# Two half-height matmuls for one in the memory projections of a two-layer decoder

## The diff under test

In chunks 4 to 15 and 66 to 79, 26 in all, each matmul becomes two: rows 0 to 63 on the upper half of the array and rows 64 to 127 on the lower half, each into a bank of its own. A chunk fills four banks, so that alternate chunks use banks 0 to 3 and 4 to 7, and VectorE sums four 256-column parts for each output. Chunks 0 to 3, 64 and 65 stay whole. As the halves share banks with other work, TensorE waits ahead of the first loop until x's 16 transposed blocks are in SBUF and chunk 3 is taken out, ahead of the second until the statistics are read and chunk 65 is taken out, and in chunk 16 until chunk 15 is taken out before it writes to bank 7.

```diff
+            def halves_chunk(c, parity, mode):
+                for p in range(NP):
+                    if p == 0:
+                        pe.wait_ge(evac_done, c + 1)
+                    pe.wait_ge(lo_ready, c * 4 + (p + 5))
+                    still, move = (wpair, ypair) if mode == "T" else (ypair, wpair)
+                    for k in range(KP * p, KP * (p + 1)):
+                        for part, a in ((0, 0), (1, S)):
+                            for j in range(2):
+                                for h in range(2):
+                                    rows = slice(h * P // 2, (h + 1) * P // 2)
+                                    moving = move[rows, k].rearrange("p h n -> p (h n)") if part == 0 else move[rows, k, 0]
+                                    last = mm(ps[:, 4 * parity + 2 * j + h, a:2 * S], still[rows, k, part, j * P:(j + 1) * P],
+                                              moving, start=(k == 0 and part == 0), stop=(k == KT - 1 and part == 1),
+                                              tile_position=(h * P // 2, 0))
+                    last.then_inc(piece_done, 1)
...
-            def kv(c0, first=0, ready=None):
+            def kv(c0, first):
+                pe.wait_ge(evac_done, c0 + 2 * first + 2)
                 with pe.Fori(first, 4, 1) as it:
                     for j in range(2):
-                        chunk(it * 2 + (c0 + j), j, ypair, "T", ready if j == 0 else None)
+                        halves_chunk(it * 2 + (c0 + j), j, "T")
                 with pe.Fori(4, 8, 1) as it:
                     for j in range(2):
-                        chunk(it * 2 + (c0 + j), j, ypair, "N")
+                        halves_chunk(it * 2 + (c0 + j), j, "N")
...
+            pe.wait_ge(xpair_ready, 8)
             kv(C_KV0, first=2)
 
             for c in range(C_POOL, C_GATE):
-                chunk(c, c % 2, xpair, "T", hooks=((3, lambda: spread_sums(2, (xpair_ready, 8))),) if c == C_POOL else ())
+                chunk(c, c % 2, xpair, "T", hooks=((3, lambda: pe.wait_ge(evac_done, C_POOL + 2)), (3, lambda: spread_sums(2, (xpair_ready, 8)))) if c == C_POOL else ())
...
             chunk(C_KV1 + 1, 1, ypair, "T")
+            pe.wait_ge(s["rs_raw"], 4)
             kv(C_KV1, first=1)
...
+            def take_halves(c, parity, dst):
+
+                dve.wait_ge(piece_done, c * 4 + 8)
+                strips = ps[:, 4 * parity:4 * parity + 4, :].rearrange("p a n -> p (a n)")
+                v.tensor_reduce(dst, strips.rearrange("p (j g n) -> p j n g", j=2, g=4), AX.X, ALU.add).then_inc(evac_done, 1)
+                dve.wait_ge(evac_done, c + 3)
```

More of the change, by code:

```diff
@@ L866, in transposed_lo, with keys @@
                     last.then_inc(done, 1)
-            def keys(c0, it, j):
+            def keys(c0, it, j, evacuate=take):
                 def work():
-                    take(it * 2 + (c0 + j), j, tmp[:, j])
+                    evacuate(it * 2 + (c0 + j), j, tmp[:, j])
                     v.tensor_tensor(xkT[:, bass.ds(it * 4 + 2 * j, 2), :], tmp[:, j], mrs_row2, ALU.mult).then_inc(s["mem_keys"], 1)
@@ L876, in kv @@
                     for j in range(2):
-                        slot(it * 2 + (c0 + j), ((END, keys(c0, it, j)),))
+                        slot(it * 2 + (c0 + j), ((END, keys(c0, it, j, take_halves)),))
                 with dve.Fori(0, 4, 1) as it:
@@ L880, in values @@
                         def values():
-                            take(it * 2 + (c0 + 8 + j), j, tmp[:, j])
+                            take_halves(it * 2 + (c0 + 8 + j), j, tmp[:, j])
                             v.tensor_tensor(xv[:, :, bass.ds(it * (2 * CH) + j * CH, CH)], tmp[:, j], mrs_col2,
```

## The program it belongs to

```python
def rms_norm(x, g):
    xf = x.astype(jnp.float32)
    y = xf * lax.rsqrt(jnp.mean(xf * xf, axis=-1, keepdims=True) + EPS)
    return (y * g.astype(jnp.float32)).astype(x.dtype)

def cross_attention(h, m, wq, wkv, wo):
    ...
    q = (h @ wq).reshape(B, S, XA_HEADS, XA_HEAD_DIM)
    k, v = jnp.split(m @ wkv, 2, axis=-1)          # m: 256 x 2048, wkv: 2048 x 4096
    ...
    s = jnp.einsum('bshd,bmhd->bhsm', q, k).astype(jnp.float32) / math.sqrt(XA_HEAD_DIM)
    p = jax.nn.softmax(s, axis=-1).astype(v.dtype)
    o = jnp.einsum('bhsm,bmhd->bshd', p, v).reshape(B, S, D_MODEL)
    return o @ wo

for l in range(DEPTH):
    ...                                            # mixing of layer l
    hx = rms_norm(x, norm_xa_g[l])
    hm = rms_norm(mem, norm_mem_g[l])
    x = x + cross_attention(hx, hm, xa_wq[l], xa_wkv[l], xa_wo[l])
```

## Where the time went without the edit

| | |
|---|---|
| median of 3 runs | 1672.18 us (1671.6 to 1672.22) |
| profiled execution, time and span | 1672.34 us, 1670.5 us |
| granted TensorE clock, mean | 0.999 |
| TensorE matmul busy | 1649.6 us (99%) |
| TensorE weight load busy (overlaps) | 1444.4 us (86%) |
| VectorE busy | 1137.9 us (68%) |
| ScalarE busy | 792.3 us (47%) |
| GpSimd busy | 183.0 us (11%) |
| chain that ended last, by engine | PE 98%, DVE 1% |

### Profiler output for the unedited kernel

One profiled execution on the slowest core, in us unless ns is written; L12 is line 12 of the kernel. 1 busy time (PEld: TensorE's weight loads), 2 busy tenths in 40 slices (PEclk: granted clock), 3 DMA queues, 4 the chain that ended last, 5 costly groups with the idle time before them and its releaser, 6 DMA issues.

```text
span 1670.5 us, 26858 instructions
## 1 busy us (share of the span) xinstructions
PE 1649.6 (99%) x9758; PEld 1444.4 (86%) x9758; DVE 1137.9 (68%) x1236; ACT 792.3 (47%) x940; POOL 183.0 (11%) x126
## 2 busy tenths in 40 slices
PE   7999999999999999999999999999999999999998
PEld 6888888888888888888888888888888888888887
DVE  5765697787776675667755667767667776666564
ACT  6633444455554444434433345555555554444332
POOL 0000041000003410034100000000000013400143
PEclk9999999999999999999999999999999999999999
DMA  8666755555555554457566665555565556554353
GB/s 276 186 194 191 227 173 179 175 168 169 166 176 169 182 178 143 143 164 230 177 189 189 187 191 175 170 170 186 154 188 180 173 173 189 182 164 146 127 189 113
DMA packets 292741, 296.53 MB, mean 178 GB/s; under 512 B 9040, under 2 KB 288848, under 8 KB 292688
## 3 DMA queue, kind: packets, MB, share of 16 engines
q1 hardware_dynamic: 292400, 295.67, 57.1%
q10 hardware_dynamic: 288, 0.14, 0.0%
HBM read 293.68 MB, written 2.10 MB: 177 GB/s over the span
## 4 chain that ended last, share of the span: by engine, by line
PE 98%; DVE 1%; DMA 0%; ACT 0%; issue 0%; SPq 0%; DVEq 0%; ACTq 0%
PE ps L262 60%; PE ps L265 30%; PE ps L339 2%; PE ps L357 1%; PE ps L285 1%; DMA xv<-mem 0%; PE ps L497 0%; PE ps L512 0%; PE ps L405 0%; PE ps L504 0%; PE ps L348 0%; PE ps L428 0%; PE ps L460 0%; PE ps L455 0%; DVE wpair L815 0%; PE ps L514 0%
## 5 line engine op out<-in xcount | busy, mean ns | idle before, releaser
L815 DVE TENSOR_TENSOR wpair<-raw,wpair 128x1024 fp32r<-128x1024 f32 x544 | 699.3, 1296 | 320.1 <-ACT wpair L563 317.2
L563 ACT ACTIVATE wpair<-raw 128x1024 fp32r<-128x1024 f32 x544 | 575.1, 1060 | 718.1 <-PE ps L265 708.5
L262 PE MATMUL ps<-xpair,wpair 128*128 128x512 f32 x1920 | 608.3, 398 | 0.0
L262 PE MATMUL ps<-ypair,wpair 128*128 128x512 f32 x1536 | 485.5, 397 | 5.4 <-DVE ypair L903 3.0
L265 PEld LDWEIGHTS ps<-xpair,wpair 128*128 128x128 f32 x1920 | 360.6, 188 | 85.2
L265 PE MATMUL ps<-xpair,wpair 128*128 128x256 f32 x1920 | 377.9, 278 | 0.0
L265 PEld LDWEIGHTS ps<-ypair,wpair 128*128 128x128 f32 x1536 | 289.1, 188 | 68.3
L265 PE MATMUL ps<-ypair,wpair 128*128 128x256 f32 x1536 | 302.4, 278 | 0.0
L262 PEld LDWEIGHTS ps<-xpair,wpair 128*128 128x128 f32 x1920 | 293.5, 189 | 1.7 <-issue 0.6
L262 PEld LDWEIGHTS ps<-ypair,wpair 128*128 128x128 f32 x1536 | 234.7, 189 | 6.6 <-issue 5.7
L262 PE MATMUL ps<-wpair,ypair 128*128 128x512 f32 x512 | 160.8, 395 | 0.0
(11 more groups left out here) (182 smaller groups left out, 915.3 us busy)
## 6 DMA issues: line engine op xcount, KB each, us to landing
raw<-xa_wkv SPq DMA_DIRECT2D x128, 512.0 KB, 3.9
raw<-w_in_odd SPq DMA_DIRECT2D x128, 512.0 KB, 3.9
raw<-w_in_even SPq DMA_DIRECT2D x96, 512.0 KB, 3.8
raw<-xa_wq SPq DMA_DIRECT2D x64, 512.0 KB, 3.4
raw<-xa_wo SPq DMA_DIRECT2D x64, 512.0 KB, 3.4
raw<-w_out_even SPq DMA_DIRECT2D x32, 512.0 KB, 3.7
raw<-w_out_odd SPq DMA_DIRECT2D x32, 512.0 KB, 4.2
xv<-mem SPq DMA_DIRECT2D x8, 512.0 KB, 6.6
```

The source lines that it names most:

```text
L262: mm(ps[:, 2 * parity + j, :], still[:, k, 0, j * P:(j + 1) * P], move[:, k].rearrange("p h n -> p (h n)"), start=(k == 0), stop=False)
L563: fn(wpair[:, KP * p:KP * (p + 1), 0, :], raw[:, p], ACT.Copy).then_inc(hi_ready, 1)
L815: v.tensor_tensor(wpair[:, kp, 1, :], raw[:, p], wpair[:, kp, 0, :].bitcast(F32), ALU.subtract).then_inc(lo_ready, 1)
```

## Forecast, written ahead of the run

The prediction took TensorE to bound the kernel, busy in all of each 50 us in both memory projections. Pairs (8 us) plus waits (6.6 us) gave about +15 us, so 1687 us, range 1656 to 1710 us.

## Timing with the edit

Change in run time: +0.62%.

The changed kernel takes 1681.89 us (median of 3 runs, 1681.79 to 1683.69) against 1672.18 us: a ratio of 1.0062, 95% interval 1.0045 to 1.0079. The profiled execution has a span of 1680.0 us, 9.5 us more than before, and a mean granted clock of 0.997.

What follows compares the result with a forecast made beforehand.

Steps and rivals of the forecast that it cites:

- The halves gain nothing: In the 26 split chunks, two half-height streams side by side take as long as one whole matmul: no gain.
- the 3.7 of four narrower tiles: Rival for the split chunks: both streams together reach only 3.7 columns per ns, 13.2 us per chunk, about 1735 us.
- The allowance of 5 ns per pair: Split chunks: near-full overlap, with 5 ns allowed for each of 64 pairs in 26 chunks, 8 us.
- The wait for x's transposes: Ahead of chunk 4: its start moves from about 65.2 us to x's last blocks at 70.25 us, 5 us.
- The wait ahead of chunk 66: TensorE waits for chunk 65's take-out, after 0.40 us idle and 1.23 us of work: 1.6 us.
- The longer sum: VectorE's four-bank sum takes about twice 1.23 us but stays off the path, VectorE being busy 30.1 of 50 us.
- The forecast of +15 us: Whole kernel: 8 us for pairs plus 6.6 us of waits, giving 1687 us; chance of slower 0.70.
- The strongest way to a faster kernel: Splitting removes the loss between 2.22 and 2.4 columns per ns, 0.83 us per chunk: about 1657 us; chance of faster 0.22.
- 11.07 us for a chunk: Memory projections: a chunk of 64 whole matmuls takes 11.07 us, from 289 matmuls in 50 us; 26 chunks 288 us.

## Afterwards

### Why the prediction was right in the main

**The main cause.** The kernel became 9.7 us slower because TensorE, busy nearly all the time before, now waits twice at the seams where PSUM banks change hands: 5.5 us ahead of chunk 4 for x's transposes, followed by about 2.1 us lost to a halved clock, and 1.7 us ahead of chunk 66 until chunk 65 is taken out. With these waits added alone and every matmul whole, the kernel took 1682.77 us, as the changed one does (1681.89 us). With 22 split chunks, each projection's first in banks that were free by then, neither wait appeared and it took 1673.43 us, a ratio to before of 1.0007 (0.9998 to 1.0017).

The longer wait stands a chunk earlier than the banks that it guards. By the kernel's text chunk 4 writes to banks 0 to 3, and x's transposes hold banks 4 to 7, which only chunk 5 uses. In the changed kernel's trace VectorE had taken chunk 3 out of banks 2 and 3 at 63.80 us (62.58 + 1.22), before TensorE went idle at 64.29 us. So these rows speak for it that the same wait placed behind chunk 4 would have left no gap there; no run moved that wait alone.

**The halves gain nothing: right.** The prediction held that two half-height streams side by side take as long as one whole stream, because the moving columns per half stay the same. The trace after shows 578 half matmuls in 50 us where 289 whole ones ran, and 11.146 us per chunk in both kernels. Together the two streams reach 4.41 columns per ns (49,152 in 11.146 us), and not the 3.7 of four narrower tiles that the prediction priced as a rival. The Trainium skill, "TensorE: Matmul & The Clock Gate", section "The mechanism", says that matmuls on different row groups run concurrently; the trace agrees, at two halves for the time of one. With 16 matmuls of one half ahead of 16 of the other in each piece the kernel took 2232.16 us; a chunk took 32.11 us at half clock, where interleaved halves at half clock would take 20.5 us (an estimate from 1.28 us for eight of them).

**The allowance of 5 ns per pair, 8 us in all: wrong.** It was a guess, and measured as nothing: ten split chunks take 111.46 us, ten whole ones 111.46 us. The Trainium skill, "TensorE: Matmul & The Clock Gate", section "Measured speedup vs the span model", gives about 4 ns for each further tile of a group; by it a chunk of 64 pairs would be 0.26 us longer, as an estimate. Here, where the pairs follow each other without a gap, no run shows that, and the measurement decides.

**The wait for x's transposes: right in place, too small in price.** The prediction put 5 us on it, from the time chunk 4 used to start and the time the last block of x was ready. The idle time is 5.5 us, and the clock was left out: the granted clock was 1.00 when TensorE went idle, fell to 0.50 before it resumed at 69.80 us, and came back between 74 and 76 us, four to six microseconds into chunk 4. With 22 unused matmuls in the gap the clock stayed at 1.00, and the stretch from chunk 3 to chunk 5 became 2.08 us shorter; the kernel took 1680.33 us. The Trainium skill, "TensorE: Matmul & The Clock Gate", section "What's actually happening", says that the idle engine is throttled to 1.2 GHz and that activity releases it; this trace agrees for the gap of 5.5 us, with a granted clock of 0.50.

**The wait ahead of chunk 66: right.** 1.6 us were forecast from the take-out's start and length; 1.7 us of idle time are there. From chunk 65's sum to chunk 66's 1.99 us are lost, 0.3 us more than the idle time; with the waits added alone and whole matmuls it is 1.96 us, so the split has no part in it. The clock stayed at 1.00 there.

**The longer sum: off the path, as said.** Adding four 256-column parts for each output takes VectorE 2.29 us instead of 1.23. In the run with 22 split chunks and no such wait VectorE is busy for 35.2 and 35.6 of 50 us, and the chunks are not longer.

**The size.** The forecast of +15 us was made of 8 us for pairs and 6.6 us of waits. Measured were 0 for pairs, 7.2 us of waits, about 2.1 us of clock and 0.4 us for leaving the split form, with 0.6 us more lost around the two waits than their idle time and the clock explain, and a start 0.8 us earlier in the profiled run. Two errors of opposite sign partly cancelled: that the time came out near the forecast is in part luck.

**What stays open.** The strongest way to a faster kernel was that splitting removes the loss between the 2.2 columns per ns measured and 2.4. It does not: the rate stays at 24,576 columns in 11.146 us, 2.205 per ns. (The prediction's 11.07 us for a chunk came from a window's count, which includes matmuls that reach over its edges; by the starts of VectorE's sums a chunk takes 11.146 us, and the loss against 2.4 is 0.91 us per chunk and not 0.83.) At half clock whole matmuls reached 1.2 columns per ns (1,536 in 1.28 us), twice which is 2.4, an estimate; so the loss shows at full clock alone. What causes it no run here tells.

### What to carry to other kernels

Splitting a matmul that already fills the array's rows gives twice the instructions and the same columns per half: by these runs expect no gain in time, and price what else the split needs, here PSUM banks. Where TensorE is the bottleneck, a wait for banks at a seam between stages counts in full, and after the longer gap (5.5 us, not 1.7) the clock added to it. Put each wait right ahead of the first write to the banks that it guards, and look for an assignment of banks in which the first chunk of the new form uses banks that nobody holds. In the run with the two groups of banks exchanged and the split begun two chunks later, the same split cost nothing that the times could tell.

### What the runs showed of the hardware

- Going between whole and half-height matmuls costs 0.20 us each way: in the run with 22 split chunks and no new wait at the seams, the first chunk behind each change took 11.35 us instead of 11.146. The Trainium skill, "TensorEngine Tiling (Array Packing)", section "Key Properties", says that a change of tiling mode drains the engine; the trace agrees in that each change costs time, but does not show the drain itself.
- Two half-height streams, interleaved, in float32r and each in its own bank, added no time to each other here: 11.146 us per chunk for both forms at full clock, and 1.28 us for four whole matmuls or eight halves at half clock.
- With 16 matmuls of one half before 16 of the other, the granted clock was 0.50 in the split stretches. In the first it had fallen in the 5.5 us gap and did not come back. In the second it was 1.00 to the end of the gap of 1.7 us, which did not lower it in the changed kernel, and 0.52 on average over the four microseconds from 1084 us, just after it. It returned when whole matmuls followed (0.77 in 462 to 464 us, then 1.00). A TensorE that the profile shows as fully busy can thus be at half clock, and its busy share alone would not tell; what holds the clock down in this order is open.
